# Sums of squares of the history rows from a token-major copy, on ScalarE

**Profiler page.** The page is one execution under the profiler, slowest core; times in us unless marked ns, Lnnn a source line. Parts: engine busy times, 40 slices in busy tenths (PEclk is TensorE's granted clock), DMA queues, the critical chain, the costliest instruction groups (busy, mean ns, idle before and its releaser), DMA issues.

```text
span 287.5 us, 5617 instructions; the slowest of 8 cores (284.1 to 287.5 us)
## 1 busy us (share of the span) xinstructions
PE 274.9 (96%) x2127; PEld 262.4 (91%) x2127; DVE 103.5 (36%) x227; ACT 64.2 (22%) x127; POOL 38.3 (13%) x42
## 2 busy tenths in 40 slices
PE   7759999999999999999999999999999999999991
PEld 8549999999999879999999999999999999999990
DVE  0346357663618439142852133222222222000003
ACT  2476123332402501000314241000000002110101
POOL 2241132533000006102312100000000000010100
PEclk9998999999999999999999999999999999999997
DMA  6995202248042003999999999999999999920001
GB/s 143 309 327 195 73 2 74 74 136 304 2 146 73 0 2 88 215 324 348 337 340 351 178 87 306 300 339 345 332 347 326 272 336 347 327 104 0 2 0 74
DMA packets 18098, 56.70 MB, mean 197 GB/s; under 512 B 3348, under 2 KB 3608, under 8 KB 18072
## 3 DMA queue, kind: packets, MB, share of 16 engines
q1 hardware_dynamic: 17632, 55.29, 62.7%
q10 hardware_dynamic: 440, 1.06, 1.7%
HBM read 55.22 MB, written 1.12 MB: 196 GB/s over the span
## 4 chain that ended last, share of the span: by engine, by line
PE 91%; DMA 4%; DVE 1%; SPq 1%; ACT 1%; issue 1%; DVEq 0%; ACTq 0%
PE ps L1087 35%; PE ps L1166 30%; PE ps L1372 14%; PE ps L1315 5%; DMA xh_raw<-x_hist 4%; PE ps L1246 2%; DVE kv_lo L732 1%; ACT kv_hi L580 0%; PE ps L1096 0%; PE ps L1173 0%; SPq L441 0%; DVE rstd L1074 0%; PE ps L1304 0%; PE ps L1273 0%; PE ps L1265 0%
## 5 line engine op out<-in xcount | busy, mean ns | idle before, releaser
L1166 PE MATMUL ps<-kv_hi,xh_mov 128*128 128x512 f32 x336 | 64.1, 326 | 3.7 <-ACT kv_hi L580 3.3
L1166 PEld LDWEIGHTS ps<-kv_hi,xh_mov 128*128 128x128 f32 x336 | 52.8, 192 | 9.6 <-issue 4.7
L1087 PE MATMUL ps<-xn,more 128*128 128x129 f32 x446 | 50.6, 274 | 0.0
L1087 PEld LDWEIGHTS ps<-xn,more 128*128 128x128 f32 x446 | 50.2, 191 | 0.0
L1166 PE MATMUL ps<-kv_lo,xh_mov 128*128 128x512 f32 x168 | 36.0, 324 | 1.1 <-DVE kv_lo L732 1.1
L1166 PEld LDWEIGHTS ps<-kv_lo,xh_mov 128*128 128x128 f32 x168 | 28.1, 191 | 3.9 <-issue 1.4
L1087 PE MATMUL ps<-xn,ring 128*128 128x129 f32 x256 | 28.9, 274 | 0.0
L1087 PEld LDWEIGHTS ps<-xn,ring 128*128 128x128 f32 x256 | 28.7, 191 | 0.0
L1372 PE MATMUL ps<-hid,more 128*128 128x129 f32 x236 | 26.7, 274 | 0.0
L1372 PEld LDWEIGHTS ps<-hid,more 128*128 128x128 f32 x236 | 26.5, 191 | 0.0
L1063 DVE TENSOR_TENSOR gu<-ps,rstd 128x258 f32<-128x258 f32 x22 | 9.4, 426 | 43.4 <-PE ps L1087 43.3
(11 more groups left out here) (225 smaller groups left out, 251.1 us busy)
## 6 DMA issues: line engine op xcount, KB each, us to landing
more<-w_gu SPq DMA_DIRECT2D x28, 512.0 KB, 18.7
ring<-w_gu SPq DMA_DIRECT2D x16, 512.0 KB, 19.3
more<-w_down SPq DMA_DIRECT2D x11, 512.0 KB, 17.6
ring<-w_quo SPq DMA_DIRECT2D x8, 512.0 KB, 5.1
more<-w_out SPq DMA_DIRECT2D x8, 512.0 KB, 15.6
ring<-w_kv SPq DMA_DIRECT2D x7, 516.0 KB, 13.1
xh_raw<-x_hist SPq DMA_DIRECT2D x5, 512.0 KB, 3.7
ring<-w_down SPq DMA_DIRECT2D x5, 512.0 KB, 19.4
```

Source lines behind the costliest of these rows:

```text
L1087: ins = pe.matmul(out, w[:, i, :], mov(k), start=begin and i == 0, stop=end and i == len(ks) - 1)
L1166: ins = pe.matmul(out, tokens(j, x, k), c(w[:, k]), start=first and head, stop=last and w is kv_lo)
```

**Old kernel.**

| what | value |
|---|---|
| time, median of 3 runs | 289.22 us |
| time of the profiled execution | 289.06 us |
| span of the slowest core (spans of all: 284.1 to 287.5) | 287.5 us |
| TensorE (PE) busy | 274.9 us, 96% |
| VectorE (DVE) busy | 103.5 us, 36% |
| ScalarE (ACT) busy | 64.2 us, 22% |
| GpSimd (POOL) busy | 38.3 us, 13% |
| history products (L1166), 504 shown | 64.1 + 36.0 us |
| reduction of the squares (L760) | x7, mean 2002 ns |
| bytes moved by the DMA engines | 56.70 MB |

**Computes.**

```python
def rmsnorm(x, g):
    r = x * rsqrt(mean(x * x, axis=-1) + EPS)      # over the 1024 channels of a token
    return r * g
hn = rmsnorm(x, g_mix)
proj = hn @ w_in                                   # q, k, v, o, gates, u
h, C1, n1, m1 = mlstm_chunkwise(q, k, v, i, f, C0, n0, m0, 128)
mix = concat([head_rmsnorm(h, g_head) * sigmoid(o), (pool(u) @ w_pool) * pool_scale])
x = x + mix @ w_out
h2 = rmsnorm(x, g_ffn)
x = x + (silu(h2 @ w_gate) * (h2 @ w_up)) @ w_down
y = rmsnorm(x, g_final)
```

**Patch.** The history tokens are loaded a second time, with tokens on the partitions and the 1024 channels of a token in its row (`x_rows`, seven loads of 512 KB). ScalarE squares a row tile in place and adds up each row in the same instruction (`accum_out`), which gives a column of `hist_ssq`. The reductions on VectorE and the seven products on TensorE are gone, and the root for the history tokens reads SBUF instead of PSUM. The row tiles alternate between the last two tiles of `k_hist`, which are written only later, and `sq`; their loads stand between the loads of the history tiles in SyncE's program, and those no longer wait for the squares.

```diff
--- before.py
+++ after.py
@@ -118,6 +118,7 @@
 
     x_own_d = inp("x_own", [P, KT, E])
     x_hist_d = inp("x_hist", [HT, P, KT, P])
+    x_rows_d = inp("x_rows", [HT, P, D])
     vecs_d = inp("vecs", [P, NVEC])
     consts_d = inp("consts", [P, NCONST])
     w_kv_d = inp("w_kv", [KT, P, KV])
@@ -192,7 +193,7 @@
     rg_row = place("rg_row", [H, 2, P])
     cols = place("cols", [P, 2, H])
     small = place("small", [P, 8, H])
-    hist_ssq = place("hist_ssq", [P, 2, P])
+    hist_ssq = place("hist_ssq", [P, HT])
     s_row = place("s_row", [H, 8])
     s_diag = place("s_diag", [H, 3, H])
     s_bc = place("s_bc", [P, 3, H])
@@ -270,7 +271,7 @@
     inv_count = consts[:, CONST["inv_count"]].rearrange("p (g t) -> p g t", g=G)
     run = consts[:, CONST["run"]]
     pad = consts[:, CONST["pad"]].rearrange("p (j q) -> p j q", j=HT)
-    sq_h = sq[:, 0:KT * P].rearrange("p (k t) -> p k t", k=KT)
+    x_rows = [k_hist[:, HT - 2:HT].rearrange("p j w -> p (j w)"), sq[:, 0:D]]
     sq_own = sq[:].rearrange("p (k t) -> p k t", k=KT)
 
     with ExitStack() as ctx:
@@ -298,7 +299,8 @@
         half_in = sem("half_in")
         stored = sem("stored")
         rows_out, rows_in = sem("rows_written"), sem("rows_in")
-        xh_hi, xh_lo, xh_sq, xh_ssq, xh_sum = (sem(n) for n in ("xh_hi", "xh_lo", "xh_sq", "xh_ssq", "xh_sum"))
+        xh_hi, xh_lo, row_ssq = (sem(n) for n in ("xh_hi", "xh_lo", "row_ssq"))
+        rows_at = [sem(f"row_in{i}") for i in range(2)]
         w_hi, w_lo = sem("w_hi"), sem("w_lo")
         kv_done, g_evac, k_evac, v_evac, wv_pool, wv_dve = (sem(n) for n in (
             "kv_done", "g_evac", "k_evac", "v_evac", "wv_pool", "wv_dve"))
@@ -388,17 +390,15 @@
         UNIT_BANK = (5,) + (4, 3) * (U_POOL // 2 - 1) + (4, 7, 2, 3, 4)
         GU_BANK = (0, 2, 4)
         OUT_BANK = (7, 2, 3, 4) * 2
-        FIRST_MORE = {J_MORE: ((kv_done, HT + 1), (xh_sq, HT)), J_MORE + NMORE[0] + NMORE[1]: (at("outer_done"), (xh_ssq, HT))}
+        FIRST_MORE = {J_MORE: ((kv_done, HT + 1), (xh_lo, HT)), J_MORE + NMORE[0] + NMORE[1]: (at("outer_done"), (row_ssq, HT))}
         WARM_UP = 14
         GATES_AFTER = 4
-        SUMS_AFTER = 4
-        SUMS_IN = {2: (), 3: (0, 1), 4: (2,), 5: (3, 4), 6: (5,)}
-        LAST_SUM_AFTER = 6
+        GATES_AT = 4
+        ROWS_IN = (0, 1) * (HT // 2 - 1) + (0, 1, 1)
         OWN_BREAKS = (3, 5, 6)
         WV_POOL = (0, 1, 2)
         WV_BREAK = 4
         TOTAL_COL = 64
-        SSQ_COL = 2 * N
         DOWN_BANK = (7, 0, 2, 3, 4, 5, 1, 7)
 
         block = ctx.enter_context(nc.Block())
@@ -408,13 +408,20 @@
             def load_hist(j):
                 if j >= 3:
                     sp.wait_ge(xh_lo, j - 2)
-                    sp.wait_ge(xh_sq, j - 2)
                 ks = slice(K1 if j < 2 else 0, KT)
                 sp.dma_start(xh_raw[:, j % 3, ks], x_hist_d[j, :, ks]).then_inc(xh_in[j % 3], 16)
 
             def load_first(j):
 
                 sp.dma_start(xh_raw[:, j, 0:K1], x_hist_d[j, :, 0:K1]).then_inc(first_in[j], 16)
+
+            def load_rows(j):
+
+                if j == 1:
+                    sp.wait_ge(*at("own_ssq"))
+                elif j:
+                    sp.wait_ge(row_ssq, j if j == HT - 1 else j - 1)
+                sp.dma_start(x_rows[ROWS_IN[j]], x_rows_d[j]).then_inc(rows_at[ROWS_IN[j]], 16)
 
             def source(j):
                 if j < J_Q:
@@ -459,8 +466,12 @@
             sp.dma_start(wg_raw[:], w_g_d).then_inc(wg_in, 16)
             sp.dma_start(x_own[:], x_own_d).then_inc(x_own_in, 16)
             sp.dma_start(consts[:], consts_d).then_inc(consts_in, 16)
+            load_rows(0)
             for j in range(3, HT):
                 load_hist(j)
+                load_rows(j - 2)
+            load_rows(HT - 2)
+            load_rows(HT - 1)
             for j in range(J_Q, J_MORE):
                 load_chunk(j)
             sp.wait_ge(kv_done, HT + 1)
@@ -590,13 +601,10 @@
                 act.wait_ge(first_in[j], 16)
                 act.activation(xh_mov[j][:, 0, 0:K1], xh_raw[:, j, 0:K1], ACT.Copy).then_inc(ev["first_hi"], 1)
 
-            def hist_square(j):
-                act.wait_ge(xh_in[j % 3], 16 * (j // 3 + 1))
-                if j:
-                    act.wait_ge(xh_ssq, j)
-                else:
-                    act.wait_ge(*at("own_ssq"))
-                act.activation(sq_h, xh_raw[:, j % 3], ACT.Square).then_inc(xh_sq, 1)
+            def row_squares(j):
+
+                act.wait_ge(rows_at[ROWS_IN[j]], 16 * ROWS_IN[:j + 1].count(ROWS_IN[j]))
+                act.activation(x_rows[ROWS_IN[j]], x_rows[ROWS_IN[j]], ACT.Square, accum_out=hist_ssq[:, j:j + 1]).then_inc(row_ssq, 1)
 
             def hist_keys(j):
                 act.wait_ge(kv_done, j + 1)
@@ -623,22 +631,22 @@
             act.wait_ge(*at("rows_zeroed"))
             act.activation(wg_row[:, :, 0:H], wg_f[:, :, 0:H], ACT.Copy).then_inc(ev["wg_hi"], 1)
             act.activation(wg_row[:, :, 32:32 + H], wg_f[:, :, H:2 * H], ACT.Copy).then_inc(ev["wg_hi"], 1)
-            hist_square(0)
             hist_keys(0)
             hist_keys(1)
             hist_hi(3)
+            row_squares(0)
             act.wait_ge(*at("own_ssq_sum"))
             act.activation(own_rstd[:], ps[:, 7, 0:E], ACT.Sqrt, bias=eps[:], scale=1.0 / D).then_inc(ev["own_std"], 1)
-            hist_square(1)
+            row_squares(1)
             act.wait_ge(*at("own_xn"))
             act.activation(xn_mov[:, :, 0, :], own_f[:, :, C0:E], ACT.Copy).then_inc(ev["own_xn_hi"], 1)
-            hist_square(2)
+            row_squares(2)
             hist_hi(4)
             hist_keys(2)
-            hist_square(3)
+            row_squares(3)
             hist_hi(5)
             hist_keys(3)
-            hist_square(4)
+            row_squares(4)
             hist_hi(6)
             hist_keys(4)
             act.wait_ge(*at("rows_out"))
@@ -646,11 +654,11 @@
             act.activation(gf[:, 0, :], own_rows[32:32 + H], ACT.Identity, bias=rows("b_row", 32, H))
             act.activation(gi[:, 1, :], own_rows[64:64 + H], ACT.Copy)
             act.activation(gf[:, 1, :], own_rows[96:96 + H], ACT.Copy).then_inc(ev["gates_rows"], 1)
-            hist_square(5)
-            hist_square(6)
+            row_squares(5)
+            row_squares(6)
             hist_keys(5)
-            act.wait_ge(xh_sum, HT)
-            act.activation(hist_rstd[:, 0, :], ps[:, 7, SSQ_COL:SSQ_COL + HT], ACT.Sqrt, bias=eps[:], scale=1.0 / D)\
+            act.wait_ge(row_ssq, HT)
+            act.activation(hist_rstd[:, 0, :], hist_ssq[:], ACT.Sqrt, bias=eps[:], scale=1.0 / D)\
                .then_inc(ev["hist_std"], 1)
 
             act.wait_ge(*at("row_sum"))
@@ -752,12 +760,6 @@
                 else:
                     ins = dve.tensor_copy(u_fm[:, n - U_U, :], bank)
                 ins.then_inc(unit_evac, 1)
-
-            def hist_sum(j):
-                dve.wait_ge(xh_sq, j + 1)
-                if j >= 2:
-                    dve.wait_ge(xh_sum, j - 1)
-                dve.tensor_reduce(hist_ssq[:, j % 2, :], sq_h.rearrange("p k t -> p t k"), AX.X, ALU.add).then_inc(xh_ssq, 1)
 
             def hist_gates(j):
 
@@ -800,23 +802,19 @@
                               ALU.subtract).then_inc(ev["wg_lo"], 1)
             hist_gates(1)
             hist_values(1)
-            hist_sum(0)
             dve.wait_ge(*at("own_std"))
             dve.reciprocal(own_rstd[:], own_rstd[:]).then_inc(ev["own_rstd"], 1)
             dve.wait_ge(*at("own_rstd"))
             dve.tensor_tensor(own_f[:], x_own[:], across(own_rstd[:], KT), ALU.mult).then_inc(ev["own_xn"], 1)
             dve.wait_ge(*at("own_xn"))
             dve.tensor_tensor(hn[:], own_f[:], along(vec("g_mix"), E), ALU.mult).then_inc(ev["own_hn"], 1)
-            hist_sum(1)
             hist_gates(2)
             hist_values(2)
             sample_product(0)
             sample_product(1)
-            hist_sum(2)
             sample_product(2)
             hist_gates(3)
             hist_values(3)
-            hist_sum(3)
             sample_product(3)
             sample_product(4)
             dve.wait_ge(*at("gates_done"))
@@ -824,14 +822,11 @@
                .then_inc(ev["rows_out"], 1)
             hist_gates(4)
             hist_values(4)
-            hist_sum(4)
             sample_product(5)
             sample_product(6)
             hist_gates(5)
             hist_values(5)
-            hist_sum(5)
             sample_product(7)
-            hist_sum(6)
 
             f_own, i_own = gf[:, 0, CHUNK], gi[:, 0, CHUNK]
             dve.wait_ge(*at("gates_rows"))
@@ -1167,18 +1162,13 @@
                         if last and w is kv_lo:
                             ins.then_inc(kv_done, 1)
 
-            def sum_squares(j):
-
-                pe.wait_ge(xh_ssq, j + 1)
-                pe.matmul(ps[:, 7, SSQ_COL + j:SSQ_COL + j + 1], hist_ssq[:, j % 2, :], ones[:, 0:1], start=True, stop=True).then_inc(xh_sum, 1)
-
```

(10 more changed lines are left out.)

**Forecast.** The prediction took TensorE's stream to bound the kernel from 20.36 us until the last normalisation; 289.22 us minus 1.04 us for the seven products gave 288.18, taken as 288.2 us, in 8 of 10 cases between 287.5 and 288.9 us.

**Outcome.** The kernel needs nearly the same time, 0.33% less.

The changed kernel takes 287.85 us, the median of 22 runs, against 288.87 us for the kernel before in as many runs. The ratio of the two is 0.9967, with a 95% interval of 0.9952 to 0.9981: about 0.95 us gained (289.22 x 0.0033), at least 0.55 and at most 1.39 us. In some executions of either kernel the cores of one die run at a lower granted clock and the time is several per cent longer (311.52 us here, 314.39 us before); the ratios and their intervals leave such executions out. The profiled execution took 288.49 us, against 289.06 us before.

A forecast was written before the change was run, and what follows sets the result against it.

The forecast's parts named there:

- TensorE's stream alone sets the end: From 20.36 us until the last normalisation the chain of waits is TensorE alone; only its stream's losses and waits count.
- the term: Seven small matmuls summing squares across partitions leave TensorE's stream: five chain pieces, together 1.04 us, with nothing replacing them.
- the sum: Whole kernel: 289.22 us before, minus 1.04 us for the removed products, gives 288.18 us, taken as 288.2 us.
- nothing given back later: Behind the removed products, late weight loads and the stream move up with TensorE rather than holding the gain back.
- faster by over 0.2%: Whole kernel's time: chance 0.72, against 0.22 for within 0.2% and 0.06 for slower by over 0.2%.
- VectorE's work run beside TensorE: VectorE's seven reductions run beside TensorE's stream, so they do not count towards the time.
- idle DMA time: From 20.3 us on DMA engines are 28% busy; later 512 KB row loads, an estimated 2.0 us each, fit there.
- the way to a slower kernel: At the start, the first row load shares engines with weights and history; TensorE slips 2.0 us: 290.2 us; slower, chance 0.06.
- The sum that ScalarE adds to each square: On ScalarE, seven 128x1024 squares of 1.06 us, one after 10.67 us of idleness, leave room for an added sum.
- the granted clock of 0.93: In the stretch from 20.3 us on, TensorE's clock should stay 0.93, since TensorE's start is the same.

**Why the prediction was right.**

**What bounds the kernel.** The prediction said that TensorE's stream alone sets the end from about 20 us on. It does, but for one place, which comes below. With 14 us of reductions put back on VectorE the history stretch of TensorE stayed at 74.08 us, and the kernel was no slower (287.33 us against 287.85 us, the ratios to the kernel before 0.9946, 0.9907 to 0.9985, and 0.9967, 0.9952 to 0.9981).

**The main cause.** The kernel is faster because seven one-column products, each a full load of 128x128 weights with one column streamed through in two passes, have left TensorE's stream. Taking only them out of the kernel before gave a ratio of 0.9965 (0.9952 to 0.9978), the whole change 0.9967 (0.9952 to 0.9981), and the stretch in which they stand went from 75.48 to 74.09 us. Putting only them back, waiting for nothing, brought 75.53 us and 289.77 us, 1.0024 of the kernel before (1.0001 to 1.0047).

**The size of the term.** The prediction took their cost from the chain of waits: 0.34 + 0.12 + 0.34 + 0.12 + 0.12 = 1.04 us, so 288.18 us. The true price is 1.40 us. The term was too small because part of a small product's price falls to its neighbours in the chain: with the products gone, the history products and the gate products around them were also 0.36 us shorter in sum. The difference of the starts of two marks that both kernels share, here 75.48 us before and 74.08 us after, shows the whole.

**Why the sum came out nevertheless.** The prediction had nothing given back later. There was: 0.22 to 0.27 us in the pooling products, on every core. 1.40 - 0.24 = 1.16 us against the predicted 1.04 us; the missed 0.36 us and the missed 0.24 us nearly cancel, and that was luck. The measured gain, 0.55 to 1.39 us by its interval, can't tell the two sums apart; the traces can. The distance from 288.2 to 287.85 us is not the sum's either: it began from 289.22 us, the median of 3 runs, while 22 runs gave 288.87 us for the kernel before, 0.35 us less. The forecast of faster by over 0.2% came out at 0.33%, with an interval (0.19 to 0.48%) that just reaches below the 0.2%.

**What gave it back.** The prediction had VectorE's work run beside TensorE. In one place it does not: TensorE's third unit of pooling products waits until VectorE has copied out the first. In the changed kernel VectorE is 0.36 us late there, and TensorE stands still until 0.27 us (on other cores 0.23 us) after the copy. The loss is there in every kernel in which the copy is late: also with the seven products put back, without the row loads, and with the reductions put back, where VectorE loses the 0.36 us at an earlier instruction. It is absent from the kernel before and from the one with only the products taken out, where the copy ends 0.34 us ahead of the load. This reading rests on the program and the traces; no run changed the copy alone. Why VectorE is 0.36 us late stays open.

**The loads.** The prediction put the seven row loads of 3.67 MB into idle DMA time and named as the way to a slower kernel that the first delays the start, for 290.2 us. The DMA share between 20 and 44 us rose from 0.28 to 0.58, and TensorE had no wait there. Without any of the loads the history stretch was the same 74.08 us and the time 287.79 us. TensorE's long run of products started no later for them: at 18.85 us in the mean of the eight cores with the loads, at 19.03 us without. That way did not open.

**ScalarE.** The sum that ScalarE adds to each square was expected to find room. It costs 0.18 us a tile, as a read of the accumulator behind the square, and ScalarE waited 2.05 us for TensorE right behind the last one.

**The clock.** The prediction expected the granted clock of 0.93 between 20 and 44 us to stay. On the slowest core it was 0.88 after. Nothing shows that as a property of the change: between 20 and 45 us it lay between 0.93 and 1.00 on the eight cores of the kernel before, and in the changed kernel it was 1.00 on seven cores and 0.89 on one. All that the cores differ by lies ahead of the sum of the own tokens' squares; from there to the end of the chain they agree to 0.06 us in the changed kernel (239.74 to 239.80 us, before 240.93 to 240.94 us). So the slowest core is the one that reached this sum last, and how late it does varies by more than the change is worth.

**The price and the weight load.** A pass is one weight load with its columns streamed. The pooling products, with 144 columns, take 3.92 us for 32 passes, 0.12 us each; the products with one column take 1.46 us for 14 where all stand together, 0.10 us each. So little difference for 143 columns speaks for the weight load as what is paid for. The Trainium skill, TensorE: Matmul & The Clock Gate, section "LDWEIGHTS (loading the stationary operand)", has a weight load take its number of columns divided by 1.2 in ns, whatever the number of rows, which is 107 ns for 128 columns. By that, seven products of two passes are an estimated 1.49 us. The traces agree as to the size: the stretch lost 1.40 us in five places and 1.58 us in one. The duration that the trace records for one such load is longer, 188 to 192 ns, so in the stream the loads must overlap.

**What to carry to other kernels.**

On an engine that never rests, a tiny instruction is worth its place in the stream: here 0.20 us for a product with one column, whose weights are loaded like any other's, while 14 us of reductions on an engine beside it were worth nothing. Price such an instruction by the distance between two marks that stay, before and after it, rather than by its pieces in the chain, which leave out what falls to its neighbours. And count the marks further down as well, since a part of a gain can be given back in a place that the change doesn't touch. When an idle stretch of the busy engine is put down to nothing, look in the program for what it may wait for, and measure how far ahead that was done in both kernels: a margin of 0.34 us was enough here and one of 0.36 us less was not. An engine with two thirds of its time idle can still own such a margin.

**What the runs showed of the hardware.**

**A core's slow stretch at the start sets the slowest core.** Two cores of one execution of the changed kernel, between 20 and 45 us (columns: length, busy us of PE, PEld, DVE, ACT, POOL, granted clock, DMA share, GB/s):

```profile
core 1: us, PE busy (x) PEld busy (x) DVE busy (x) ACT busy (x) POOL busy (x), PEclk, DMA share, GB/s
20.00:45.00 25.00, 25.00 (x162) 22.76 (x161) 12.18 (x16) 10.42 (x16) 4.97 (x3) 1.00 0.64 210
...
core 5: us, PE busy (x) PEld busy (x) DVE busy (x) ACT busy (x) POOL busy (x), PEclk, DMA share, GB/s
20.00:45.00 25.00, 25.00 (x144) 22.59 (x145) 9.99 (x13) 9.41 (x13) 5.00 (x3) 0.89 0.59 203
```

At a granted clock of 0.89, between the levels of 1.2 and 2.4 GHz, TensorE started 144 products in 25 us, at 1.00 it started 162. The same 138 history products took 24.61 us on core 5 and 21.93 us on core 1, 2.7 us more, over twice what the change brought. Both had been waiting on and off for the first weights up to then. In the kernel before, the mark behind this stretch was reached between 39.97 and 43.87 us, in the changed one between 39.74 and 44.36 us, and the last core to reach it was the slowest of the chip in both.

**The accumulator's read is an instruction of its own.** One square with a sum on ScalarE shows as two: 1.06 us for the square and 0.18 to 0.19 us for the read of the sum.

**A late start of VectorE can move to another instruction.** Counted from the first state product, VectorE is 0.36 us late in the changed kernel at the scores (idle 0.51 us ahead of them instead of 0.15 us). With its seven reductions put back the wait there is 0.16 us again, and it is late by as much at the copy of the state (idle 6.32 us instead of 5.96 us). With only the seven products taken out of the kernel before it is late at a copy of a query unit (idle 2.18 us instead of 1.81 us), where nobody waits for it. Each is the same on all eight cores, and the operations around it are the same in all these kernels. The program ahead differs, but which part of it counts was not tried.

**From VectorE's copy to TensorE's next weight load.** In the 40 traces (five kernels, eight cores) in which TensorE stood still ahead of the third pooling unit, its first weight load started 0.23 to 0.27 us after the end of the copy that it waits for.
